# The first mixer in one block: normed half, pooled half, gating half, with the window sums on GpSimd

**Profiler page.** How to read it: one execution, slowest core, us unless ns; L and a number is a source line. 1 busy time by engine, 2 the same in 40 slices (tenths; PEclk the granted TensorE clock), 3 DMA queues, 4 the chain that set the end, 5 groups by cost and what they waited for, 6 DMA issues and landing times. The chain is left out here.

```text
span 3801.2 us, 62276 instructions
## 1 busy us (share of the span) xinstructions
PE 3201.2 (84%) x26174; PEld 2598.5 (68%) x26174; DVE 2259.3 (59%) x3957; ACT 1296.1 (34%) x2197; POOL 113.6 (3%) x160
## 2 busy tenths in 40 slices
PE   6679998976999958975765757999999799869998
PEld 5568877644887757843753745888787677657787
DVE  7578876686787566766456455454333546663344
ACT  1233334324333342144323325221233326542233
POOL 0000000200000000000101100000000000000000
PEclk9889999998999979988997988999999898989999
DMA  7235562102334212310000012232212232022231
GB/s 292 99 128 177 171 173 105 68 23 61 123 144 141 87 51 108 125 52 28 5 21 21 4 39 98 89 111 100 78 67 89 78 137 87 1 83 89 89 94 67
DMA packets 64423, 342.37 MB, mean 90 GB/s; under 512 B 15248, under 2 KB 16785, under 8 KB 28433
## 3 DMA queue, kind: packets, MB, share of 16 engines
q1 hardware_dynamic: 61904, 330.75, 25.3%
q0 software_dynamic: 2240, 7.64, 0.6%
HBM read 327.58 MB, written 10.79 MB: 89 GB/s over the span
## 5 line engine op out<-in xcount | busy, mean ns | idle before, releaser
L263 DVE TENSOR_TENSOR weight_lo<-weight_ring,weight_hi 128x1024 fp32r<-128x1024 f32 x341 | 418.7, 1229 | 163.7 <-ACT weight_hi L248 158.4
L248 ACT CAST weight_hi<-weight_ring 128x1024 fp32r<-128x1024 f32 x341 | 355.7, 1043 | 152.6 <-PE banks L418 62.8
L416 PE MATMUL banks<-hT_hi.1,weight_hi 128*128 128x512 f32 x864 | 348.8, 404 | 24.0 <-PEq L380 22.8
L418 PE MATMUL banks<-hT_hi.1,weight_lo 128*128 128x512 f32 x864 | 342.8, 397 | 0.0
L417 PE MATMUL banks<-hT_lo.1,weight_hi 128*128 128x512 f32 x864 | 342.8, 397 | 0.0
L416 PEld LDWEIGHTS banks<-hT_hi.1,weight_hi 128*128 128x128 f32 x864 | 164.3, 190 | 64.2 <-issue 26.0
L417 PEld LDWEIGHTS banks<-hT_lo.1,weight_hi 128*128 128x128 f32 x864 | 164.4, 190 | 38.1 <-issue 1.4
L418 PEld LDWEIGHTS banks<-hT_hi.1,weight_lo 128*128 128x128 f32 x864 | 164.0, 190 | 38.5
L416 PE MATMUL banks<-hT_hi.3,weight_hi 128*128 128x512 f32 (+1 forms) x512 | 175.2, 342 | 7.9 <-PEq L380 7.9
L417 PE MATMUL banks<-hT_lo.3,weight_hi 128*128 128x512 f32 (+1 forms) x512 | 174.1, 340 | 0.0
L418 PE MATMUL banks<-hT_hi.3,weight_lo 128*128 128x512 f32 (+1 forms) x512 | 174.0, 340 | 0.0
(11 more groups left out here) (691 smaller groups left out, 7796.2 us busy)
## 6 DMA issues: line engine op xcount, KB each, us to landing
weight_ring<-ff SPq DMA_DIRECT2D x64, 1024.0 KB, 4.8
weight_ring<-ada SPq DMA_DIRECT2D x48, 1024.0 KB, 4.9
weight_ring<-up SPq DMA_DIRECT2D x44, 1024.0 KB, 4.9
weight_ring<-ada_ffn SPq DMA_DIRECT2D x24, 1024.0 KB, 5.0
weight_ring<-down SPq DMA_DIRECT2D x20, 1024.0 KB, 4.8
first_blocks.1<-ada_mix SPq DMA_DIRECT2D x12, 1024.0 KB, 15.7
weight_ring<-ada_mix SPq DMA_DIRECT2D x12, 1024.0 KB, 4.8
weight_ring<-cv_in SPq DMA_DIRECT2D x8, 1024.0 KB, 4.9
```

Source lines behind the costliest of these rows:

```text
L248: self.nc.scalar.copy(hi, raw).then_inc(self.hi_made, 1)
L263: self.nc.vector.tensor_tensor(lo, raw, hi.bitcast(F32), ALU.subtract).then_inc(self.lo_made, 1)
L416: nc.tensor.matmul(out, w_hi, x_hi, start=first, stop=False)
L418: return nc.tensor.matmul(out, w_lo, x_hi, start=False, stop=last)
```

**Timings so far.**

| | us |
|---|---|
| median of 3 runs | 3805.64 (3802.0 to 3807.56) |
| the profiled execution, its own time | 3803.02 |
| span of its trace | 3801.2 |
| TensorE (PE) busy | 3201.2 (84%) |
| VectorE (DVE) busy | 2259.3 (59%) |
| ScalarE (ACT) busy | 1296.1 (34%) |
| GpSimd (POOL) busy | 113.6 (3%) |

**Computes.**

```python
def _spatial_gating(u, v, ln_g, ln_b, ws, bs):
    v = _layer_norm(v, ln_g, ln_b)
    nb, s, _ = v.shape
    vh = v.reshape(nb, s // CHUNK, CHUNK, A_HEADS, A_HEAD_DIM)   # chunks of 128 tokens, 4 heads of 128
    mixed = jnp.einsum('hpq,bnqhd->bnphd', ws, vh) + bs.T[None, None, :, :, None]
    return u * mixed.reshape(nb, s, A_WIDTH)                     # A_WIDTH = 512

def _centred_mean_minus_self(z, window):
    ...                                                          # sum of the window around t
    return total / count[None, :, None] - z

def _multiscale_pool(z, pool_w, pool_scale):                     # windows 2, 4, 8, 16, one for each group of 128
    ...
    y = jnp.einsum('bsgc,gcd->bsgd', pooled.astype(z.dtype), pool_w)
    return y.reshape(nb, s, B_WIDTH) * pool_scale

def _sgu_pool_mixer(h, w_in, sgu_ln_g, sgu_ln_b, ws, bs, pool_w, pool_scale, w_out):
    proj = h @ w_in                                              # 1024 -> 3 x 512
    u_a = jax.nn.gelu(proj[..., :A_WIDTH])
    v_a = jax.nn.gelu(proj[..., A_WIDTH:2 * A_WIDTH])
    z_b = proj[..., 2 * A_WIDTH:]
    out_a = _spatial_gating(u_a, v_a, sgu_ln_g, sgu_ln_b, ws, bs)
    out_b = _multiscale_pool(z_b, pool_w, pool_scale)
    return jnp.concatenate([out_a, out_b], axis=-1) @ w_out
```

**Change tried.** The three halves of the input product come in the order v (normed), z (pooled), u (gating), and the mixer is one stage. v keeps tokens on partitions; u now has features on partitions. The token mix takes the normed v as the stationary operand, so its result has features on partitions, and the bias is added by a second matmul with one row of ones. The gate therefore writes `mixT` directly, with no transposes. GpSimd does the window sums. The pool products run on TensorE between the pieces of u. All small tables are loaded at the start of the stage. The twelve side blocks ride as 4, 2, 1 and 5 with v, z, u and the output product (before: 5, 2 and 5 with uv, z and the output product). The removed lines inside the mixer are those shown above.

```diff
@@ -86,7 +86,7 @@
 FIRST_ADA = "ada_mix0"
 
 MAIN = [
-    ("ab_uv", token_plan(1024, DK)), ("ab_z", feature_plan(512)), ("ab_out", token_plan(D, DK)),
+    ("ab_v", token_plan(512, DK)), ("ab_z", feature_plan(512)), ("ab_u", feature_plan(512)), ("ab_out", token_plan(D, DK)),
     ("up0", feature_plan(2 * FFN)), ("down0", token_plan(D, FK)),
     ("cv_in", feature_plan(2 * D)), ("cv_out", token_plan(D, DK)),
     ("up1", feature_plan(2 * FFN)), ("down1", token_plan(D, FK)),
@@ -102,7 +102,7 @@
 WEIGHTS = MAIN + list(ADAS.items())
 
 SIDES = {
-    "ab_uv": [("ada_ffn0", 0, 5)], "ab_z": [("ada_ffn0", 5, 2)], "ab_out": [("ada_ffn0", 7, 5)],
+    "ab_v": [("ada_ffn0", 0, 4)], "ab_z": [("ada_ffn0", 4, 2)], "ab_u": [("ada_ffn0", 6, 1)], "ab_out": [("ada_ffn0", 7, 5)],
     "up0": [("ada_mix1", 0, 12), ("ada_ffn1", 0, 8)], "down0": [("ada_ffn1", 8, 4)], "up1": [("ada0", 0, 12)],
     "b_qk": [("ada0", 12, 3)], "lora": [("ada0", 15, 2)], "rkv0": [("ada0", 17, 3)], "rkv1": [("ada0", 20, 3)],
     "out0": [("ada0", 23, 1)], "ff1_0": [("ada1", 0, 12)],
@@ -1119,154 +1119,191 @@
         return mods[name][:, 2 * DK:3 * DK, 0]
     def sgu_pool_mixer(hT, out_stage):
         with stage():
...
             mixT = sb("mixT", [P, DK, SEQ])
+            left = LeftOperand("ab_out", lambda k: mixT[:, k:k + 2, :], SEQ)
             with stage():
+                PAD = 16
+                ZW = SEQ + 2 * PAD
+                v = sb("v", [P, LAT_T, 512])
+                z = sb("z_padded", [P, 4, ZW])
+                u = sb("gelu_of_u", [P, 2, SEQ])
                 lng, lnb = sb("sgu_gain", [P, 512]), sb("sgu_bias", [P, 512])
                 stats = sb("bn_stats", [P, LAT_T, 6])
                 mv = sb("mean_var", [P, LAT_T, 2])
                 inv = sb("inv_std", [P, LAT_T])
...
+                wsT = sb("ws_transposed", [P, A_HEADS, P])
+                bs = sb("spatial_bias", [1, A_HEADS * P])
+                pool_w = sb("pool_w", [P, 4, P])
+                pool_scale = sb("pool_scale", [P, 4])
+                inv_count = sb("inv_count", [P, 4, SEQ])
+                pooled = sb("pooled", [P, 2, SEQ])
+                sums = sb("window_sums", [P, 2, ZW])
+                loaded, v_done, evac = sem("loaded"), sem("v_done"), sem("evacuated")
                 chained, var_ready, root_ready, zeroed = sem("vector_step"), sem("var_ready"), sem("root_ready"), sem("zeroed")
+                normed, mixed, gated = sem("v_normed"), sem("tokens_mixed"), sem("gated")
+                pool_step, pooled_made, pool_mm, pool_scaled = sem("pool_step"), sem("pooled_made"), sem("pool_product"), sem("pool_scaled")
+                n_loads = 7
+                whole = slice(0, SEQ)
+                v_first = weights.at["pe"]
+                z_first, u_first = v_first + DK // 2, v_first + DK // 2 + 4
+                Z0, MIX0, U0 = 4, 8, 12
+                POOL_BANK = (5, 6, 0, 2)
                 with nc.Block() as block:
                     @block.sync
                     def _(sp):
                         sp.dma_start(lng[:], rows("sgu_g")).then_inc(loaded, 16)
                         sp.dma_start(lnb[:], rows("sgu_b")).then_inc(loaded, 16)
...
+                        for dst, name in ((wsT, "wsT"), (bs, "bs"), (pool_w, "pool_w"), (pool_scale, "pool_scale")):
+                            sp.dma_start(dst[:], dram[name]).then_inc(loaded, 16)
+                        sp.dma_start(inv_count[:], dram["inv_count"].partition_broadcast(P)).then_inc(loaded, 16)
+                        weights.load(sp, "ab_u")
                     @block.tensor
                     def _(pe):
...
+                        token_products(pe, "ab_v", lat_tiles, lambda p, kk, i: tuple(
+                            h[:, 2 * p + kk, i * P:(i + 1) * P] for h in hT), v_done, evac)
+                        feature_products(pe, "ab_z", hT, [whole], evac, g0=Z0)
+                        pe.wait_ge(loaded, 16 * n_loads)
+                        pe.wait_ge(evac, Z0 + 1)
+                        pe.wait_ge(normed, LAT_T)
+                        for h in range(A_HEADS):
+                            to = ps[(MIX0 + h) % NROT]
+                            for t in range(LAT_T):
+                                part = to[:, t * P:(t + 1) * P]
+                                nc.tensor.matmul(part, v[:, t, h * P:(h + 1) * P], wsT[:, h, :], start=True, stop=False)
+                                last = nc.tensor.matmul(part, ones[0:1, :], bs[:, h * P:(h + 1) * P], start=False, stop=True)
+                            last.then_inc(mixed, 1)
+                        def pool_product(g):
+                            pe.wait_ge(pooled_made, g + 1)
+                            nc.tensor.matmul(ps[POOL_BANK[g]][:], pool_w[:, g, :], pooled[:, g % 2, :], start=True, stop=True).then_inc(pool_mm, 1)
+                        def after_piece(j):
+                            if j == 1:
+                                pe.wait_ge(evac, Z0 + 4 + 1)
+                                pool_product(0)
+                            if j == 2:
+                                pe.wait_ge(evac, Z0 + 4 + 2)
+                                pool_product(1)
+                                pe.wait_ge(gated, 1)
+                            if j == 3:
+                                pe.wait_ge(evac, Z0 + 4 + 3)
+                                pool_product(2)
+                                pe.wait_ge(gated, 2)
+                                pool_product(3)
+                        feature_products(pe, "ab_u", hT, [whole], evac, g0=U0, after_piece=after_piece)
                     @block.gpsimd
                     def _(pool):
+                        step = Chain(pool, pool_step)
                         nc.gpsimd.memset(z[:, :, 0:PAD], 0.0).then_inc(zeroed, 1)
                         nc.gpsimd.memset(z[:, :, PAD + SEQ:ZW], 0.0).then_inc(zeroed, 1)
+                        pool.wait_ge(loaded, 16 * n_loads)
+                        pool.wait_ge(zeroed, 2)
+                        for g in range(4):
+                            window = 2 << g
+                            src = z[:, g, :]
+                            pool.wait_ge(evac, Z0 + g + 1)
+                            for level in range(g + 1):
+                                lo, off = (2 << level) - 1, 1 << level
+                                dst = sums[:, level % 2, :]
+                                step(nc.gpsimd.tensor_tensor(dst[:, lo:ZW], src[:, lo:ZW], src[:, lo - off:ZW - off], ALU.add))
+                                src = dst
+                            at = PAD + window // 2 - 1
+                            if g >= 2:
+                                pool.wait_ge(pool_mm, g - 1)
+                            step(nc.gpsimd.tensor_tensor(pooled[:, g % 2, :], src[:, at:at + SEQ], inv_count[:, g, :], ALU.mult))
+                            nc.gpsimd.tensor_tensor(pooled[:, g % 2, :], pooled[:, g % 2, :], z[:, g, PAD:PAD + SEQ], ALU.subtract).then_inc(pooled_made, 1)
+                            pool.wait_ge(pooled_made, g + 1)
                     @block.scalar
                     def _(act):
...
+                        def copy_z(j):
+                            act.wait_ge(weights.piece_used, z_first + j + 1)
+                            nc.scalar.copy(z[:, j, PAD:PAD + SEQ], ps[(Z0 + j) % NROT][:]).then_inc(evac, 1)
+                        def gelu_u(j):
+                            act.wait_ge(weights.piece_used, u_first + j + 1)
+                            if j >= 2:
+                                act.wait_ge(gated, j - 1)
+                            nc.scalar.activation(u[:, j % 2, :], ps[(U0 + j) % NROT][:], ACT.Gelu_apprx_tanh).then_inc(evac, 1)
+                        def scale_pooled(g):
+                            act.wait_ge(pool_mm, g + 1)
+                            nc.scalar.mul(mixT[:, 4 + g, :], ps[POOL_BANK[g]][:], pool_scale[:, g:g + 1]).then_inc(pool_scaled, 1)
+                        for p in range(DK // 2 + 2):
                             weights.hi(act)
...
+                        for t in range(LAT_T):
+                            act.wait_ge(v_done, t + 1)
+                            nc.scalar.activation(v[:, t, :], ps[t][:], ACT.Gelu_apprx_tanh).then_inc(evac, 1)
+                        weights.hi(act)
+                        copy_z(0)
                         act.wait_ge(var_ready, 1)
                         nc.scalar.activation(inv[:], inv[:], ACT.Sqrt).then_inc(root_ready, 1)
+                        for j in range(1, 4):
+                            weights.hi(act)
+                            copy_z(j)
+                        act.wait_ge(loaded, 16 * n_loads)
+                        weights.hi(act)
+                        gelu_u(0)
+                        weights.hi(act)
+                        gelu_u(1)
+                        scale_pooled(0)
+                        gelu_u(2)
+                        scale_pooled(1)
+                        act.wait_ge(gated, 2)
```

(84 more changed lines are left out.)

**Forecast.** Bound by a chain with little TensorE work, 45 us before the output product: 17 us stay, 28 come off, 3 more from side-sum wait and clock, in sum 31 us; forecast 3774 us, range 3762 to 3787.

**Effect.** The kernel needs nearly the same time, 0.34% less.

The changed kernel took 3793.65 us, median of 10 runs (3789.66 to 3796.15), against 3806.63 us for the kernel before, also 10 runs (3798.84 to 3812.03). The ratio is 0.9966, 95% interval 0.9958 to 0.9974: faster by 13 us, where 31 were forecast.

The account below looks back on a forecast made before the run.

Parts of the forecast that it names:

- The path in the 45 us before the output product: From the first stage's last product to the output product: LayerNorm tail, load wait and window sums leave; 28 us come off.
- The token mix at 9 us: Token mix on TensorE's path: 5.4 us before, with as many bias matmuls again, say 9 us.
- A TensorE that falls less often to its low clock: TensorE clock, 0.50 during the load wait before: fewer falls, 3 us together with a shorter wait for first-half side sums.
- POOL's sums fit in the time they have: Window sums on POOL: 18 operations, about 26 us, just fit in 45 us; several us may be exposed.
- the path from the last pool product to the output product: End of the mixer stage: 2 us stay on TensorE's path.
- the way to a slower kernel: POOL beside busy VectorE triples time per operation, slows weight splits, delays output product 50 us: 3812 us; slower 0.03.
- The wait for the side sums of the first half: First half's side sums: a shorter wait, 3 us together with a TensorE less often at its low clock.
- waited 0.9 us for the normed rows and not 2: Token mix: it waits some 2 us for the normed rows, which stay on TensorE's path.

**Why the prediction went the right way and less than half of the gain came.**

The main cause of the measured outcome, 13 us gained where 31 were forecast, is the order of the token mix on TensorE: 16 products with 128 rows (partitions summed over) and 16 bias matmuls with one row come in turn, and time is lost at each change between the two kinds. The mix takes 21.1 us. With a bias matmul of 128 rows, the same order and the same count, it takes 8.8 us, and the kernel 3773.25 us against 3802.74 us for the kernel before: 29.5 us gained. With the one-row matmuls kept and put behind all the products it takes 7.5 us, and the kernel 3778.39 us. A change costs 0.19 us at the high level of TensorE's clock (2.4 GHz) and 0.29 us at the low one (1.2 GHz).

Of the 12.3 us between 21.1 and 8.8 the changes themselves are about half: 32 matmuls at 0.41 us in place of 0.22 us are 6 us, an estimate for the high level throughout. The rest is the clock, which was at its low level for some 18.5 us of the mix, and for 3.4 us of it with the bias of 128 rows. The Trainium skill, page "TensorEngine Tiling (Array Packing)", section "Key Properties", says that a change of the tiling mode drains TensorE. The trace agrees in that a change costs time; that the one-row matmul is such a change of mode, and that the loss is a drain, no run here shows.

Point by point:

- **The path in the 45 us before the output product.** The prediction said that the LayerNorm tail (11 us), the wait for the tables (12 us) and the gating and window sums on VectorE (22 us) would leave the path. They did, but for the gate, for which the end of the stage waits. After the change nothing waits for the tables, and the normalizing runs beside the products of the pooled half.
- **The token mix at 9 us.** This is the step that failed. It was sized as 32 more passes of the kind that took 5.4 us for 32, as if a pass with one row were a pass like another. By itself it is: 32 one-row passes in a row take 3.83 us, as many with 128 rows 3.81 us. Only the changes between them cost, and the clock that fell with them. The mis-sized term measured 21.1 us, 12.1 us more than was put down.
- **A TensorE that falls less often to its low clock.** This failed too. The clock fell some 2.5 us after the mix began and stayed low to its end, though TensorE waited for nothing in it. In both kernels with the alternating bias (the changed one, and the one without window sums) the mean granted clock over the mix was 0.56 and 0.54, that is mostly the lower of the two levels, 1.2 of 2.4 GHz. In the latter kernel it had been 1.00 for the 23 us before. Without the alternation it was 1.00 with the one-row matmuls behind the products, 0.81 with the bias of 128 rows, and 1.00 with that bias and no window sums. In the changed kernel the first 12 matmuls of the gating half also ran at the low clock, 0.43 us apart and not 0.23: another 2.4 us.
- **POOL's sums fit in the time they have.** They did: 18 operations in 24.9 us, and no matmul waited for them. What was missed is the price for VectorE. While POOL worked, VectorE's operations of 0.55 and 0.69 us took 1.31 to 1.65 us, and a side sum of 4.0 us took 9.75 us. TensorE then waited 4.2 us for a weight split and ran the next 12 matmuls at the low clock, again 2.4 us; and the end of the stage took 4.8 us, where 2 us were put down for the path from the last pool product to the output product. The prediction had named this slowing, but only as the way to a slower kernel, and its price does not add up: 50 us on top of the forecast 3774 us are 3824, not 3812. Without the window sums each of these operations was back at its undisturbed time, and the output product started 11.3 us earlier in the trace. The Trainium skill, page "SBUF — State Buffer", section "SBUF: two separate sides", says that VectorE, with two inputs from SBUF, and GpSimd take the port pair they share by an exclusive lock and that the later one blocks. The trace agrees in the main: three slowed operations with two inputs each end 0.54 or 0.55 us after one of POOL, somewhat less than the 0.69 us that they take alone. One with a single wide input (0.55 us alone) was slowed to 1.31 us and ends 0.29 us after one of POOL.
- **The wait for the side sums of the first half.** The prediction gave 3 us to a shorter wait here and to the clock together. The wait alone brought most of that: the fifth piece of weights starts at 87.4 us and not at 90.0 us.

By the terms, in the trace: 12.1 us for the mix, 4.2 for the weight split, 2.4 for the low clock behind it, 2.8 for the end of the stage, 2.4 for the low clock after the mix, less 1.1 us because the mix waited 0.9 us for the normed rows and not 2. That is 22.8 us, and the output product starts 22.9 us later than forecast (8.1 us earlier than before, and not 31). The traced executions differ by 7.0 us, which fits the 8.1; the medians differ by 13.0.

What stays open is how much of the time the slowed VectorE costs. Without the window sums the traced execution took 3781.51 us, but the other three 3787.34 to 3789.23 us, so the median gains 1.9 us over the changed kernel; with the bias of 128 rows in place, leaving the sums out gains 7.5 us. From the start of the output product to the end the program is the same in all six kernels, and in their traces this part takes 3613.2 to 3620.2 us: differences of some 7 us between single executions need not come from the mixer. That TensorE's clock stayed low because of the alternation is argued from these kernels (low for 18 us and more of the mix with it, for 3.4 us or not at all without it), not shown by a run that changes the clock alone.

**What to carry to other kernels.**

A small matmul is priced by its neighbours: one row among matmuls of 128 rows costs two changes of kind. Padding the bias with zero rows, or putting all one-row matmuls together, gave back 16.5 and 11.4 us here. When work moves to POOL, price VectorE's operations beside it at somewhat over twice their time, as they were here, and look for what waits for those. After a change, a TensorE that is busy throughout a stretch in which the other engines have nothing to do is the first place to look.

**What the runs showed of the hardware.**

- A matmul of fp32 with 128 columns, which is two passes, took 0.22 us at the high clock in a row with others of its kind, whether it has one row or 128; with one and 128 rows in turn it took 0.41 us, and 0.72 us at the low clock.
- TensorE's granted clock fell to its low level in stretches in which its matmuls came without a gap. With the alternating bias it fell some 2.5 us after the mix began (1.7 us in the kernel without window sums, with a clock of 1.00 for the 23 us before the mix) and stayed low to the end of the mix; with the bias of 128 rows it was low for 3.4 us and came back within the mix.
- VectorE's operations of 128x512 in fp32 took 1.31 to 1.65 us beside POOL's operations and 0.55 to 0.69 us without them; POOL's own, 512 to 543 columns wide, took 1.09 to 2.22 us.
